# Expert weights in six loads of 2 MB per expert, and one load of all expert biases, in a hybrid decoder block

## The diff under test

Slots are loaded in pairs: six loads of 2 MB per expert, each with 16 KB contiguous per partition on both sides. In w1 partition p of a pair has rows 2p and 2p + 1 of 256; in w2 rows 4p to 4p + 3 of 512. `w_loaded` and `w_used` have six semaphores each. So that the contraction still meets the right rows, the turns of `hn` take every second column of 256, and those of `act` every fourth of 512. The biases of all 32 experts are loaded once, behind the first expert's weights, to partitions 0 to 31 and 32 to 63. `expert_of` has the one-hot column of each item twice (partitions 0 to 31 and 32 to 63); VectorE copies the column of the coming item over 64 columns (`expert_now`), and the bias matmul contracts over 32 experts with it, behind `expert_ready`.

```diff
-        b1_rows = [modreg[32 * half:32 * half + 1, 0:1024].rearrange("p (g n) -> p g n", g=2) for half in range(2)]
+        b1_rows = [modreg[32 * half:32 * half + E, 0:1024].rearrange("p (g n) -> p g n", g=2) for half in range(2)]
...
+        hn_cols = [hn[:, 256 * (j // 2) + j % 2:256 * (j // 2) + 256:2] for j in range(4)]
+        act_cols = [act[:, j:512:4] for j in range(4)]
...
+        expert_of, expert_now = xc_flat[0:2 * E, 864:864 + ITEMS], xc_flat[0:2 * E, 912:912 + C64]
...
             def load_expert(e, wait_free):
-                for c in range(SLOTS):
-                    if c == BIAS_AT:
-                        wait_free(None)
-                        bias = b1[0, ds(e, 1), :].rearrange("a (g h n) -> a h g n", g=2, h=2)
-                        for half in range(2):
-                            sp.dma_start(b1_rows[half], bias[:, half]).then_inc(S["b1_in"], 16)
+                for c in range(0, SLOTS, 2):
                     wait_free(c)
-                    dst = ring[:, slot_of(c), :]
+                    dst = ring[:, slot_of(c):slot_of(c) + 2, :].rearrange("p s n -> p (s n)")
                     if c < KD:
-                        rows = w1[0, ds(e, 1), c * P:(c + 1) * P, :].rearrange("a p n -> p (a n)")
+                        rows = w1[0, ds(e, 1), c * P:(c + 2) * P, :].rearrange("a (p s) n -> p (a s n)", s=2)
                     else:
                         k = 2 * (c - KD)
-                        dst = dst.rearrange("p (k n) -> p k n", k=2)
-                        rows = w2[0, ds(e, 1), k * P:(k + 2) * P, :].rearrange("a (k p) n -> p (a k) n", p=P)
-                    sp.dma_start(dst, rows).then_inc(w_loaded[c], 16)
+                        rows = w2[0, ds(e, 1), k * P:(k + 4) * P, :].rearrange("a (p k) n -> p (a k n)", k=4)
+                    sp.dma_start(dst, rows).then_inc(w_loaded[c // 2], 16)
...
             def first_free(c):
-                if c is None:
-                    sp.wait_ge(S["rows_in"], 16 * ROW_LOADS)
-                elif c == 0:
+                if c == 0:
                     wait_full(sp, "oT1")
                 elif c >= HALF:
-                    slot = slot_of(c)
-                    sp.wait_ge(*release(max(m for m in range(len(STREAM)) if m % HALF == slot)))
+                    for slot in (slot_of(c), slot_of(c) + 1):
+                        sp.wait_ge(*release(max(m for m in range(len(STREAM)) if m % HALF == slot)))
             load_expert(FIRST, first_free)
+            sp.wait_ge(S["rows_in"], 16 * ROW_LOADS)
+            bias = b1[0].rearrange("e (g h n) -> h e g n", g=2, h=2)
+            for half in range(2):
+                sp.dma_start(b1_rows[half], bias[half]).then_inc(S["b1_in"], 16)
...
-                    load_expert(now, lambda c: sp.wait_ge(S["b1_used"] if c is None else w_used[c], i))
+                    load_expert(now, lambda c: sp.wait_ge(w_used[c // 2], i))
                 with sp.Else():
-                    for chunk in range(SLOTS):
-                        if chunk == BIAS_AT:
-                            sp.wait_ge(S["b1_used"], i)
-                            for _ in range(2):
-                                sp.sem_inc(S["b1_in"], 16)
-                        sp.wait_ge(w_used[chunk], i)
-                        sp.sem_inc(w_loaded[chunk], 16)
+                    for pair in range(SLOTS // 2):
+                        sp.wait_ge(w_used[pair], i)
+                        sp.sem_inc(w_loaded[pair], 16)
...
-            def turn(b, src):
+            def turn(b, columns):
                 for j in range(4):
-                    mm = pe.transpose(bank[b][:, P * j:P * j + P], src[:, P * j:P * j + P], ident)
+                    mm = pe.transpose(bank[b][:, P * j:P * j + P], columns[j], ident)
...
+            open_bank(pe, "expert_of")
+            for half in range(2):
+                mm = pe.matmul(bank_of("expert_of")[E * half:E * half + E, 0:ITEMS], ident[0:E, 0:E], one_hot,
+                               start=True, stop=True)
+            ended(mm, "expert_of")
+            pe.wait_ge(S["b1_in"], 32)
...
-                    pe.wait_ge(w_loaded[k], 16 * i + 16)
+                    if k % 2 == 0:
+                        pe.wait_ge(w_loaded[k // 2], 16 * i + 16)
...
-                    mm.then_inc(w_used[k], 1)
-                pe.wait_ge(S["b1_in"], 32 * i + 32)
+                    if k % 2:
+                        mm.then_inc(w_used[k // 2], 1)
+                pe.wait_ge(S["expert_ready"], i + 1)
                 for group in range(2):
                     for half in range(2):
                         mm = pe.matmul(bank[bU[half]][64 * group:64 * group + 64, :],
-                                       ones[32 * half:32 * half + 1, 0:C64], b1_rows[half][:, group, :],
+                                       expert_now[32 * half:32 * half + E, :], b1_rows[half][:, group, :],
                                        start=False, stop=True)
...
-                turn(bAT, act).then_inc(S["act_turned"], 1)
+                turn(bAT, act_cols).then_inc(S["act_turned"], 1)
...
-                turn(bHS, hn).then_inc(S["hsel_turned"], 1)
+                turn(bHS, hn_cols).then_inc(S["hsel_turned"], 1)
...
+            wait_full(v, "expert_of")
+            evacuated(v.tensor_copy(expert_of, bank_of("expert_of")[0:2 * E, 0:ITEMS]), "expert_of")
+            wait_evac(v, "expert_of")
...
+            v.tensor_copy(expert_now, expert_of[:, 0:1].to_broadcast([2 * E, C64])).then_inc(S["expert_ready"], 1)
...
+                v.wait_ge(S["b1_used"], i + 1)
+                v.tensor_copy(expert_now, expert_of[:, ds(i + 1, 1)].to_broadcast([2 * E, C64]))\
+                    .then_inc(S["expert_ready"], 1)
                 add_scattered(i + 1)
-                v.wait_ge(w_used[SLOTS - 1], i + 1)
+                v.wait_ge(w_used[SLOTS // 2 - 1], i + 1)
...
```

More of the change, by code:

```diff
@@ L45 @@
 SCATTER_AT = 2
-BIAS_AT = 5
 ITEMS = 48
@@ L148, in bank_plan @@
     order += [("count", 5), ("pos", 6), ("posT", 0), ("hn0", 4), ("gathered0", 2), ("rank", 7), ("keys", 3), ("end", 5),
-              ("table", 1), ("gateT", 7), ("pick", 6), ("gpick", 5)]
+              ("table", 1), ("gateT", 7), ("pick", 6), ("gpick", 5), ("expert_of", 3)]
     uses, plan = [0] * 8, {}
@@ L300, in hybrid_block @@
         pre_used = sem("pre_used")
-        w_loaded = [sem(f"w_loaded{i}") for i in range(SLOTS)]
-        w_used = [sem(f"w_used{i}") for i in range(SLOTS)]
+        w_loaded = [sem(f"w_loaded{i}") for i in range(SLOTS // 2)]
+        w_used = [sem(f"w_used{i}") for i in range(SLOTS // 2)]
         names = """const_in stage_in x_in bias_in bias_late masks_in ba_zero ba_in norm_in y_zero row_in gate_w_in
-            router_in late_in b2_in b1_in dve_chain act_chain pool_chain sqrt_x xn_ready sig_c cb_ready ba_read sp_in sp_exp g_ready gbc_ready
+            router_in late_in b2_in b1_in expert_ready dve_chain act_chain pool_chain sqrt_x xn_ready sig_c cb_ready ba_read sp_in sp_exp g_ready gbc_ready
             diff_ready decay_ready conv_sig qkv_ready z_sig ss_ready rs_sqrt kn_ready U0_ready mask_ready
@@ L799, in _ @@
             open_bank(pe, "gathered0")
-            ended(turn(bHS, hn), "gathered0")
+            ended(turn(bHS, hn_cols), "gathered0")
             pe.wait_ge(S["item_ready"], 1)
@@ L875, in _ @@
                 mm.then_inc(S["sg_turned"], 1)
-                turn(bHS, hn).then_inc(S["hsel_turned"], 1)
+                turn(bHS, hn_cols).then_inc(S["hsel_turned"], 1)
                 pe.wait_ge(S["actT_ready"], i + 1)
                 for c in range(KD, SLOTS):
-                    pe.wait_ge(w_loaded[c], 16 * i + 16)
+                    if c % 2 == 0:
+                        pe.wait_ge(w_loaded[c // 2], 16 * i + 16)
                     w = ring[:, slot_of(c), :].rearrange("p (k n) -> p k n", k=2)
@@ L886, in _ @@
                                            w[:, kk, 512 * group:512 * group + 512], start=k == 0, stop=k == KD - 1)
-                    mm.then_inc(w_used[c], 1)
+                    if c % 2:
+                        mm.then_inc(w_used[c // 2], 1)
             pe.wait_ge(S["y_ready"], n_items + 1)
```

## What the kernel has to compute

```python
top_val, top_idx = lax.top_k(logits, TOP_K)              # 4 of 32 experts per token
gate = jax.nn.softmax(top_val, axis=-1)
...
def expert_block(args):                                  # tokens of one expert
    xblk, e = args
    u = xblk @ w1[e] + b1[e]                             # (1024 x 2048) weights, 2048 biases
    return swiglu_clamped(u) @ w2[e] + b2[e]             # (1024 x 1024) weights
...
def swiglu_clamped(u):
    u_glu = jnp.minimum(u[..., ::2], SWIGLU_LIMIT)
    u_lin = jnp.clip(u[..., 1::2], -SWIGLU_LIMIT, SWIGLU_LIMIT)
    return u_glu * jax.nn.sigmoid(SWIGLU_ALPHA * u_glu) * (u_lin + 1.0)
```

## Where the time went without the edit

| | |
|---|---|
| median of 3 runs | 1318.01 us (1316.62 to 1318.44) |
| profiled execution | 1318.25 us, span 1316.4 us |
| mean granted TensorE clock | 0.994 |
| busy, share of the span | PE 94%, PEld 41%, DVE 28%, ACT 16%, POOL 3% |
| moved by DMA | 465.01 MB, 353 GB/s over the span; 87.6% of 16 engines' span on SyncE's queue |
| chain that ended last | PE 57%, DMA 36%, SyncE's queue 4% |
| expert weight loads | 384 of 1024 KB, median 19.5 us from issue to landing |
| longest total waits of SyncE's queue | L416 for L884 200.9 us, L407 for L859 99.0 us |

### Its profile

The page is one execution under the profiler, slowest core; times in us unless marked ns, Lnnn a source line. Parts: engine busy times, 40 slices in busy tenths (PEclk is TensorE's granted clock), DMA queues, the critical chain, the costliest instruction groups (busy, mean ns, idle before and its releaser), DMA issues.

```text
span 1316.4 us, 16349 instructions
## 1 busy us (share of the span) xinstructions
PE 1239.0 (94%) x6151; PEld 545.7 (41%) x6151; DVE 363.7 (28%) x785; ACT 213.6 (16%) x347; POOL 43.5 (3%) x32
## 2 busy tenths in 40 slices
PE   5999999998999999999999999999999999999996
PEld 2888887865333332222333332223223333322222
DVE  0674331335222222222232222222222223222223
ACT  1304321213111111111111111111111112111112
POOL 0001621000000000000000000000000000000000
PEclk9999999999999999999999999999999999999999
DMA  9944556785899999999699999999987999999995
GB/s 343 297 136 152 192 192 222 228 282 193 344 417 418 418 418 418 418 418 418 270 392 418 418 418 416 416 417 418 418 348 310 418 417 419 418 418 417 418 418 206
DMA packets 107783, 465.01 MB, mean 353 GB/s; under 512 B 10641, under 2 KB 35314, under 8 KB 71922
## 3 DMA queue, kind: packets, MB, share of 16 engines
q1 hardware_dynamic: 102544, 459.96, 87.6%
q10 hardware_dynamic: 5090, 4.49, 1.3%
q0 software_dynamic: 128, 0.26, 0.1%
HBM read 461.80 MB, written 1.05 MB: 352 GB/s over the span
## 4 chain that ended last, share of the span: by engine, by line
PE 57%; DMA 36%; SPq 4%; issue 1%; DVE 1%; ACT 1%; ACTq 0%; DVEq 0%
DMA ring<-in_w 35%; PE bank L852 19%; PE bank L486 11%; PE bank L884 8%; PE bank L508 3%; PE bank L859 3%; PE bank L838 2%; PE bank L775 2%; PE bank L678 2%; SPq L407 2%; PE bank L709 2%; PE bank L475 1%; SPq L416 1%; DMA ring<-in_w_ada 1%; PE bank L782 1%
## 5 line engine op out<-in xcount | busy, mean ns | idle before, releaser
L852 PE MATMUL bank<-ring,gatesT 128*64 128x512 f32 x2176 | 493.5, 599 | 45.6 <-DMA ring<-in_w 43.5
L852 PEld LDWEIGHTS bank<-ring,gatesT 128*64 128x64 f32 x2176 | 149.1, 137 | 383.6 <-issue 258.4
L884 PE MATMUL bank<-ring,gatesT 128*64 128x512 f32 x1088 | 241.0, 595 | 1.1
L1313 DVE TENSOR_SCALAR gatesT<-bank 128x256 f32<-128x256 f32 x68 | 25.7, 420 | 515.4 <-PE bank L859 515.4
L1576 ACT ACTIVATE gatesT<-gatesT 128x512 f32<-128x512 f32 x34 | 21.4, 631 | 763.6 <-DVE gatesT L1313 763.6
L486 PE MATMUL bank<-hT,ring 128*128 128x256 f32 x640 | 140.8, 379 | 0.0
L884 PEld LDWEIGHTS bank<-ring,gatesT 128*64 128x64 f32 x1088 | 75.2, 137 | 144.9 <-issue 135.8
L486 PEld LDWEIGHTS bank<-hT,ring 128*128 128x128 f32 x640 | 120.4, 190 | 16.2 <-issue 0.4
L1295 DVE TENSOR_TENSOR x_sb<-x_sb,bank 128x512 f32<-128x512 f32 x136 | 84.3, 682 | 30.4 <-PE bank L838 30.4
L1327 DVE TENSOR_TENSOR gatesT<-bank,area 128x512 f32<-128x512 f32 x34 | 23.5, 692 | 200.0 <-PE bank L884 200.0
L838 PE MATMUL bank<-gatesT 64*128 64x512 f32 x280 | 69.6, 615 | 0.8 <-DVE gatesT L1327 0.8
(11 more groups left out here) (271 smaller groups left out, 669.3 us busy)
## 6 DMA issues: line engine op xcount, KB each, us to landing
ring<-in_w SPq DMA_DIRECT2D x384, 1024.0 KB, 19.5
ring<-in_w_ada SPq DMA_DIRECT2D x24, 1024.0 KB, 8.4
ring<-in_w_in SPq DMA_DIRECT2D x20, 1024.0 KB, 5.3
ring<-in_w_out SPq DMA_DIRECT2D x4, 1024.0 KB, 10.8
ring<-in_w_branch_gdn SPq DMA_DIRECT2D x4, 512.0 KB, 4.7
ring<-in_w_branch_lru SPq DMA_DIRECT2D x4, 512.0 KB, 5.9
area<-modreg ACTq DMA_DIRECT2D x28, 64.0 KB, 7.0
x_sb<-in_x SPq DMA_DIRECT2D x2, 512.0 KB, 6.0
```

The costliest lines, as they stand in the source:

```text
L852: mm = pe.matmul(bank[bU[half]][64 * group:64 * group + 64, :], hsel[:, k % 4, C64 * (k // 4):C64 * (k // 4) + C64], w[:, at:at + 512], st ...
L884: mm = pe.matmul(bank[bY][64 * group:64 * group + 64, :], actT[:, k % 4, 64 * (k // 4):64 * (k // 4) + 64], w[:, kk, 512 * group:512 * gro ...
```

## Forecast, written ahead of the run

The prediction took the expert weight loads as the bound, 30.44 us per expert against TensorE's 26.9. Terms -23.7 - 6.2 + 6.6 + 5.1 + 0.5 + 0.35 gave -17.4 us, so 1300.9 us, range 1287 to 1318.

## On the chip

Faster: a run takes 1.0% less time than it did.

The changed kernel takes 1303.44 us (median of four runs, 1302.84 to 1305.85), the one before 1317.32 us in the runs beside them. The ratio is 0.9899, with a 95% interval of 0.9883 to 0.9914. Forecast were 1300.9 us and a range of 1287 to 1318. The profiled execution took 1302.84 us, 15.4 less than that of before; the forecast of the sum was 17.4; between the medians of the runs side by side it is 13.9. I go through the 15.4 us stage by stage, since the stages are read from the two profiles.

The account below looks back on a forecast made before the run.

Parts of the forecast that it names:

- the three chains: Loop's expert loads: 30 in three unbroken stretches, restarting after items 11 and 23, whose expert repeats; TensorE's work lies between.
- Term a: Period of one expert load in the loop: falls from 30.44 to 29.65 us, times 30 loads, -23.7 us.
- b: Each chain's first load: the wait before the bias loads, which lets the queue run dry, goes; -6.2 us.
- c: Chain starts: a pair is free only when its second chunk is read, so the first load goes later; +6.6 us.
- e: Each chain's first load: the fifth pair waits for the item's second w2 chunk; 3 x 0.2, about +0.5 us.
- Term d: Chain ends: two w1 chunks of matmuls behind the last arrival, 3.66 us in place of 1.94; +5.1 us.
- Term f: Before the loop: TensorE waits for one more DVE copy for the one-hot bias; +0.35 us.
- A: Rival on loads: 16 KB pieces move no faster than 8 KB ones; period 30.0, 1310.7 us; chance 0.15.
- B: Rival on loads: 16 KB steps between partitions read HBM less well; period 30.7, 1330 us; chance 0.12.
- C: Rival on loads: fixed cost per piece and engine inequality are larger; 434 GB/s, period 29.0, 1282.7 us; chance 0.11.
- D: Rival on TensorE's turns of act: read with a step, they take twice as long; +3.5 us, 1304.4 us; chance 0.12.

Follow-up runs that it names:

- e1: The kernel before with only the one-hot bias change, its twelve 1 MB loads per expert kept; 1307.48 us in one run.
- e2: The changed kernel with each expert's biases loaded again by two small loads, ahead of the fourth pair; 1307.94 us in one run.
- e8: e7 with also the first w1 pair and the first w2 pair each loaded as two 1 MB loads; 1297.23 us, ratio 0.985 to the kernel before.
- e7: e5 with the last w1 pair loaded as two 1 MB loads of 8 KB pieces; 1292.76 us, ratio 0.9811 to the kernel before.
- e5: The changed kernel with the first expert's loads held until the modulation rows have landed; 1297.76 us, ratio 0.9845 to the kernel before.
- e4: The changed kernel with the first expert alone loaded by twelve 1 MB loads of 8 KB pieces; 1300.53 us in one run.
- e6: The changed kernel with a wait for the modulation rows ahead of the first expert's third pair; 1299.78 us in one run.
- e3: The changed kernel with the same six 2 MB loads per expert in 8 KB pieces, turns' steps matched; 1308.79 us in one run.

## Afterwards

### Why the prediction was right, and where it was not

**The bound and the three chains:** as forecast. 30 expert loads in three chains, TensorE waiting for the last w1 load of an expert, and its own work at the ends.

**Term a, the period (-23.7):** direction and mechanism right; that the sum is met is in part luck. Pieces of 16 KB move at 428 GB/s (forecast 425.7), 0.2 us per expert more than forecast; and the bias rows were the whole of the arrivals' lag, 0.3 us (e1, e2), where I had kept 0.09 us back for unequal engines. 30.44 to 29.38 is 1.06 us against 0.79, and multiplied by 30 it would be -31.8. But the lag of the few slow engines is not paid once per load: only its size at a chain's end counts. Behind the last w1 arrival the queue still had to move 2.9 to 3.0 MB of the 4.19 MB of w2 (213 GB/s over the 14 us from 629.36), so the arrival was 2.9 to 3.2 us behind the bytes; after, it had 3.1 to 3.25 MB to move and was 2.2 to 2.6 us behind. Counted by bytes, 30 loads at the mean rates of a full queue (417.5 and 428.3 GB/s over 180 us) are 30 x (30.14 - 29.38) = -22.8, and the three lags are -1.7 more: -24.5. A period that fell by more than I said met a factor of 30 that was too large for a part of it.

**Terms b (-6.2), c (+6.6) and e (+0.5)** are best read together, since they are one stretch. The first 60 us of each chain, before:

```profile
326.24:386.24 60.00, 59.94 (x276) 20.41 (x278) 14.55 (x34) 7.74 (x12) 0.00 (x0) 0.95 0.89 358
644.46:704.46 60.00, 59.93 (x290) 20.56 (x288) 15.14 (x35) 7.75 (x12) 0.00 (x0) 1.00 0.93 379
990.05:1050.05 60.00, 59.94 (x290) 20.57 (x288) 15.15 (x35) 7.75 (x12) 0.00 (x0) 1.00 0.93 378
```

and after:

```profile
331.20:391.20 60.00, 60.00 (x282) 20.85 (x284) 14.70 (x36) 7.74 (x12) 0.00 (x0) 0.98 0.90 374
642.14:702.14 60.00, 60.00 (x291) 20.89 (x288) 15.34 (x37) 7.74 (x12) 0.00 (x0) 1.00 0.93 386
981.01:1041.01 60.00, 60.00 (x290) 20.90 (x288) 15.34 (x37) 7.74 (x12) 0.00 (x0) 1.00 0.93 386
```

Against the rates of a full queue 8.6, 5.5 and 5.7 us are missing before, 7.6, 5.9 and 5.9 after: -0.4 in all, where the three terms give +0.9. Within this:

- b and e: the dip went as forecast, but it had hidden more than I thought. 0.8 us per chain stand at w2's slots where term e had 0.2, and in e1, with single slots, 1.5.
- c after a repeated expert: the first load is issued 645.77 - 642.14 = 3.6 us after the item's start, where it was 1.9, as forecast. The bytes come a little slower than the 1.5 us I used: 164 and 377 GB/s in 646 to 650 us make a start near 647.5, 1.9 us after the release. e8 shows that single slots would bring back only 0.1 to 0.5 us of it.
- c in the first item: this step of the prediction failed. It had 3.2 us. The first load is issued 5.3 us after the loop's start, where it was 3.9, and even these 1.4 us are not lost: over the 17.8 us from the loop's start both kernels moved the same, 259 GB/s before and 260 after, because the kernel before had a dip of its own at 336 to 340 us (274 and 344 GB/s).

With term a this makes -24.9 of the chains' -25.8; the last 0.9 us are in no term.

**Term d, pairs at the end (+5.1):** +5.4 measured; 1.71 of each end is the second chunk and 0.09 the turns. e7 takes it back.

**Term f (+0.35):** +0.9 from the first gather to the loop. In part it looks like a shift: TensorE's clock is granted at 0.50, the 1.2 GHz level, in this stretch in both kernels (in 328 to 330 us here), after a time of small matmuls and waits. Some of these slow microseconds are now ahead of the loop and not in it: its first w1 takes 15.37 us where it took 16.72. In e5 it is 9.9 us to the loop and 16.63 for that w1, with the same instructions there as in the changed kernel. A difference of one microsecond in this stage is therefore not read as an effect of anything.

**The step that failed and cost most** is half a sentence on the first expert: that its order on SyncE's queue made no difference, since the weights land "far ahead of [their] use either way". That is true of the weights. I did not ask who else had transfers in flight at 262 us. The wait in front of the bias rows had kept the first expert's loads short while ScalarE's 28 transfers of the modulation rows were under way. Without it, and with pieces twice as long, the rows come 6.7 us later (290.04 for 283.35) and the loop starts 5 us later. The wait whose removal I booked as a gain had a second effect that was a gain already. The sum has 0 for this, and it was 4.0 us. e4, e5 and e6 show it, and e5 gets 5.7 us back by the medians, 4.0 by the profiled executions.

**The rivals.** A (no faster than 8 KB) and B (slower) are out: 428 GB/s, and e3 shows 422 with 8 KB pieces in the same loads. C had the direction of the error in term a; the period went 0.27 of its 0.65 us. D, the turns of act at twice the time, did not happen: see below. By an estimate with the three cycles per packet of the Trainium skill ("DMA: Bandwidth & Descriptors", "Why small descriptors are slow (HBM only)") the period would have been 29.95; the extrapolation from rows gave 29.65, and the measured 29.38 lies further from that rule still.

### What to carry to other kernels

Where a loop is bound by a long stream of loads, look for the few small loads in the same queue: one that only a few engines carry delays the arrivals behind it (here 0.3 us of 30.4 with 8 KB of data), and the profile's mean rate doesn't show it; the gap between the mean rate and the arrivals does. Before you take away a wait or make pieces longer, list every transfer in flight on other queues at that time, and who waits for them. Pair slots in the middle of a burst and leave single the one whose arrival the consumer waits for last.

### What the runs showed of the hardware

- **Rate by length of piece,** all engines busy, loads from HBM to 128 partitions: 411 GB/s with 4 KB, 420 to 422 with 8 KB (e3: 422), 428 with 16 KB.
- **A long piece holds up another queue's short ones.** VectorE's wait for 28 transfers of 64 KB in 2 KB pieces, issued by ScalarE: 8.0 us beside 6 MB in 8 KB pieces (e1), 8.9 (e3) and 7.5 (e4), and 13.1 beside the same 6 MB in 16 KB pieces. With 4 MB in 16 KB pieces it is 9.1 (e6). About three short pieces went through for every four long ones, of 8 KB as of 16 KB.
- **An arrival comes after the mean of its bytes:** by the bytes still to come after the last w1 arrival of a chain, 2.2 to 2.6 us with 16 KB pieces, 1.5 to 1.9 with 8 KB pieces in 2 MB loads (e3), 1.2 to 2.1 with 1 MB loads (e1). With two small loads per expert it is more: 2.9 to 3.2 in the kernel before, 2.9 to 4.6 in e2. I did not look for the cause of the part that stays without them.
- **Transposes with a step in the stationary operand.** TensorE's weight loads of the turns, out<-in, count, ns min/median/max, in the changed kernel (hn with a step of two floats, act with four):

```profile
L776 PEld LDWEIGHTS bank<-cst,hT x140: 193/209/221, 324.3 to 1282.5; 128*128 128x128 f32 x140
...
L776 PEld LDWEIGHTS bank<-cst,gatesT x136: 195/209/221, 351.3 to 1281.8; 128*128 128x128 f32 x136
```

and in e3 (hn without a step, act with two):

```profile
L776 PEld LDWEIGHTS bank<-cst,hT x140: 138/140/143, 319.2 to 1288.4; 128*128 128x128 f32 x140
...
L776 PEld LDWEIGHTS bank<-cst,gatesT x136: 194/209/223, 346.3 to 1287.7; 128*128 128x128 f32 x136
```

A step of two or of four costs the same, 209 ns in place of 140 for 128 columns. The Trainium skill ("SBUF — State Buffer", "Door 1: The DMA port swizzle", the note on cachelines) says that two hits per 16-byte line are enough for full rate, which a step of two floats has; these rows do not agree, and they decide. The eight loads of an item are 0.55 us longer together, but the item only 0.09, 26.99 for 26.90, where I had 0 to 1.2: most of a weight load's time is hidden behind other work of TensorE.
